# The last chunk of the last projection with its weights as the stationary operand

## The diff under test

The last chunk of ple1 no longer goes through `dense_slot`, `take` and the turn. Its products take 128x128 blocks of w_hi and w_lo as the stationary operand and 64 columns of h3_both as the moving one, into four banks, one for each 128 output columns. The bias, loaded as one row, is multiplied by a row of ones as the first product of each bank. One sigmoid reads the four banks.

```diff
+LAST = ("ple1", CHUNKS - 1)
...
-    if _item[0] != "conv" or _item[1] % KINDS:
+    if (_item[0] != "conv" or _item[1] % KINDS) and _item != LAST:
         TURNS_AFTER.setdefault(UNIT[_item, SPC - 1] + TAIL_LAG, []).append(_item)
...
+                if s == FIRST["bout"]:
+                    sp.dma_start(bias_row[0:1], A["last_bias"]).then_inc(bias_loaded, 16)
...
+            def last_bias():
+                pe.wait_ge(bias_loaded, 16)
+                for i in range(PER):
+                    pe.matmul(banks[:, LAST_BANK + i, 0:OWN], bias_row[0:1, i * P:(i + 1) * P], ones[0:1, 0:OWN],
+                              start=True, stop=False)
+
+            def last_slot(q):
+                s = slot_of(*LAST, q)
+                pe.wait_ge(weights_split, s + 1)
+                for b in range(KPS):
+                    k = q * KPS + b
+                    if b and s == SLOTS - 1:
+                        pe.wait_ge(weights_split, s + b + 1)
+                    for i in range(PER):
+                        dst, at = banks[:, LAST_BANK + i, 0:OWN], b * CHUNK + i * P
+                        still_hi, still_lo = w_hi[:, s % RING, at:at + P], w_lo[:, s % RING, at:at + P]
+                        pe.matmul(dst, still_hi, h3_both[:, k, 0:OWN], start=False, stop=False)
+                        pe.matmul(dst, still_hi, h3_both[:, k, OWN:], start=False, stop=False)
+                        mm = pe.matmul(dst, still_lo, h3_both[:, k, 0:OWN], start=False, stop=k == KT - 1)
+                mm.then_inc(weights_used, 1)
...
-                dense_slot(stage, c, q, DENSE[stage] + c, still, 2 * OWN if both_halves(item) else TOK)
+                if item == LAST:
+                    if q == 0:
+                        last_bias()
+                    last_slot(q)
+                else:
+                    dense_slot(stage, c, q, DENSE[stage] + c, still, 2 * OWN if both_halves(item) else TOK)
...
-                if u and u <= len(UNITS) and UNITS[u - 1][1] == SPC - 1:
+                if u and u < len(UNITS) and UNITS[u - 1][1] == SPC - 1:
                     take(UNITS[u - 1][0])
...
+            act.wait_ge(weights_used, SLOTS)
+            act.wait_ge(out_ready, CHUNKS - 1)
+            act.activation(sigmoid[:, :, 0:OWN], banks[:, LAST_BANK:LAST_BANK + PER, 0:OWN], ACT.Sigmoid).then_inc(
+                sigmoid_done, 1)
...
+            j = own_tiles(LAST[1])
+            dve.wait_ge(sigmoid_done, 2 * CHUNKS)
+            step(dve.tensor_tensor(work[:, 0, :, 0:OWN], sigmoid[:, :, 0:OWN], eT[:, j, HALO:], ALU.mult))
+            dve.wait_ge(stored[LAST[1] % 2], 16)
+            dve.tensor_tensor(out_sb[:, LAST[1] % 2], work[:, 0, :, 0:OWN], h3[:, j, :], ALU.add).then_inc(out_ready, 1)
```

More of the change, by code:

```diff
@@ L269, in build @@
              ("h2", [P, KT, TOK], F32), ("u_both", [P, KT, 2 * OWN], F32R), ("work", [P, 4, PER, TOK], F32),
-             ("gate_c", [P, CHUNK], F32)],
+             ("gate_c", [P, CHUNK], F32), ("bias_row", [P, CHUNK], F32)],
             [("gap", EARLY_A), ("early_a", [P, 2, SLOT], F32), ("gap", EARLY_GAP), ("early_b", [P, 2, SLOT], F32)])
@@ L322, in build @@
         work, gate_c, conv_out, gate_T = (B[n] for n in ("work", "gate_c", "conv_out", "gate_T"))
+        bias_row = B["bias_row"]
         t_nat, out_sb, h2_sq = O["t_nat"], O["out_sb"], O["h2_sq"]
         banks = ctx.enter_context(nc.psum_tensor("banks", [P, 8, 512], F32))
-        K_BANK, SUMS_BANK, S_BANK, U_BANK, IDLE_BANK, E_BANK = 4, 5, 6, 4, 4, 4
+        K_BANK, SUMS_BANK, S_BANK, U_BANK, IDLE_BANK, E_BANK, LAST_BANK = 4, 5, 6, 4, 4, 4, 4
         STAT_COL = 300
@@ L366, in build @@
         conv_product, out_ready = sems("conv_product", "out_ready")
+        bias_loaded = sem("bias_loaded")
         stored = [sem(f"stored{i}") for i in range(2)]
@@ L1589, in _layout @@
     shared["w_conv"] = _slots(np.concatenate([c, hid, gate, b], axis=2).reshape(D, KINDS * D))
+    shared["last_bias"] = a["ple_b_gate"][1][None, (CHUNKS - 1) * CHUNK:]
     shared = {k: np.ascontiguousarray(v) for k, v in shared.items()}
```

## The program it belongs to

```python
def reference(x, p, positions, ...):
    h = x
    for i in range(DEPTH):
        u = rmsnorm(h, norm_g[i])
        ...
        h = h + y
        e = rmsnorm(p[i] @ ple_w_proj[i], ple_norm_g[i])
        h = h + jax.nn.sigmoid(h @ ple_w_gate[i] + ple_b_gate[i]) * e
    return h
```

## The kernel as it stood

| what | before |
|---|---|
| time, median of 3 runs | 690.5 us (688.7 to 702.46) |
| profiled execution, span of its slowest core | 690.9 us |
| TensorE busy | 630.3 us, 91%, 3364 products |
| weight loads of TensorE busy | 463.9 us, 67% |
| VectorE busy | 527.5 us, 76% |
| ScalarE busy | 473.0 us, 68% |
| chain of waits, by engine | TensorE 56%, VectorE 17%, DMA 15%, ScalarE 8% |
| HBM read | 183.41 MB, 266 GB/s over the span |

### Profiler output for the unedited kernel

How to read it: one execution, slowest core, us unless ns; L and a number is a source line. 1 busy time by engine, 2 the same in 40 slices (tenths; PEclk the granted TensorE clock), 3 DMA queues, 4 the chain that set the end, 5 groups by cost and what they waited for, 6 DMA issues and landing times.

```text
span 690.9 us, 8614 instructions; the slowest of 8 cores (681.4 to 690.9 us)
## 1 busy us (share of the span) xinstructions
PE 630.3 (91%) x3364; PEld 463.9 (67%) x3364; DVE 527.5 (76%) x544; ACT 473.0 (68%) x523; POOL 88.0 (13%) x96
## 2 busy tenths in 40 slices
PE   6979999998999999999999997899998998788685
PEld 6979656666888888866656555666666666565454
DVE  2586888777455545678987998888989888889876
ACT  4546777795565655697667776767667677966675
POOL 2858110002100100010000640000000000000000
PEclk9978999997999999999999999998988989999999
DMA  8586589997111115679999999999999999999993
GB/s 251 162 241 244 192 283 328 317 294 240 62 62 62 62 62 183 174 265 312 341 347 345 341 331 341 333 344 340 334 338 344 343 343 327 344 341 338 347 327 98
DMA packets 29029, 184.50 MB, mean 267 GB/s; under 512 B 3195, under 2 KB 3963, under 8 KB 8637
## 3 DMA queue, kind: packets, MB, share of 16 engines
q1 hardware_dynamic: 28480, 183.51, 79.7%
q10 hardware_dynamic: 509, 0.43, 0.2%
HBM read 183.41 MB, written 0.52 MB: 266 GB/s over the span
## 4 chain that ended last, share of the span: by engine, by line
PE 56%; DVE 17%; DMA 15%; ACT 8%; issue 3%; POOL 1%; SPq 0%; ACTq 0%; DVEq 0%; POOLq 0%
PE banks L508 15%; PE banks L510 14%; PE banks L509 14%; DVE w_lo L1178 11%; DMA w_raw<-in_w_ple 7%; ACT w_hi L890 6%; DMA w_raw<-in_w_bout 6%; PE banks L686 3%; DMA w_raw<-in_w_ckv 3%; PE banks L566 2%; PE banks L657 2%; PE banks L567 2%; PE banks L828 1%; PE banks L674 1%; PE banks L675 1%
## 5 line engine op out<-in xcount | busy, mean ns | idle before, releaser
L1178 DVE TENSOR_TENSOR w_lo<-w_raw,w_hi 128x2048 fp32r<-128x2048 f32 (+2 forms) x119 | 261.0, 2205 | 60.1 <-ACT w_hi L890 59.1
L890 ACT ACTIVATE w_hi<-w_raw 128x2048 fp32r<-128x2048 f32 (+2 forms) x119 | 217.7, 1834 | 63.5 <-PE banks L510 32.6
L566 PE MATMUL banks<-w_hi,u_both 128*128 128x512 f32 x192 | 81.5, 425 | 24.5 <-DVE w_lo L1178 24.1
L567 PE MATMUL banks<-w_lo,u_both 128*128 128x512 f32 x192 | 78.2, 407 | 0.0
L1178 DVE TENSOR_TENSOR w_lo<-early_b,w_hi 128x2048 fp32r<-128x2048 f32 x28 | 63.7, 2288 | 10.6 <-ACT w_hi L890 10.6
L1178 DVE TENSOR_TENSOR w_lo<-early_a,w_hi 128x2048 fp32r<-128x2048 f32 x28 | 63.7, 2288 | 6.5 <-ACT w_hi L890 6.3
L890 ACT ACTIVATE w_hi<-early_a 128x2048 fp32r<-128x2048 f32 x28 | 53.4, 1914 | 21.8 <-PE banks L510 13.4
L566 PEld LDWEIGHTS banks<-w_hi,u_both 128*128 128x128 f32 x192 | 37.5, 195 | 42.7 <-DVE w_lo L1178 20.7
L890 ACT ACTIVATE w_hi<-early_b 128x2048 fp32r<-128x2048 f32 x28 | 53.4, 1911 | 17.5 <-PE banks L510 9.8
L508 PE MATMUL banks<-w_hi,u_hi 128*66 128x512 f32 x128 | 52.7, 412 | 1.3 <-DVE w_lo L1178 1.3
L509 PE MATMUL banks<-w_lo,u_hi 128*66 128x512 f32 x128 | 52.6, 411 | 0.0
(11 more groups left out here) (267 smaller groups left out, 1370.6 us busy)
## 6 DMA issues: line engine op xcount, KB each, us to landing
w_raw<-in_w_conv SPq DMA_DIRECT2D x35, 1024.0 KB, 10.9
w_raw<-in_w_ple SPq DMA_DIRECT2D x20, 1024.0 KB, 16.8
w_raw<-in_w_gate SPq DMA_DIRECT2D x16, 1024.0 KB, 7.3
early_b<-in_w_conv SPq DMA_DIRECT2D x15, 1024.0 KB, 11.2
early_a<-in_w_conv SPq DMA_DIRECT2D x14, 1024.0 KB, 10.8
w_raw<-in_w_bout SPq DMA_DIRECT2D x9, 1024.0 KB, 20.5
w_raw<-in_w_aout SPq DMA_DIRECT2D x8, 1024.0 KB, 5.5
w_raw<-in_w_kv SPq DMA_DIRECT2D x7, 1024.0 KB, 8.3
```

The lines of the kernel that those rows point to most:

```text
L566: pe.matmul(dst, still[0][:, k, :], mh, start=k == 0, stop=False)
L567: mm = pe.matmul(dst, still[0][:, k, :], ml, start=False, stop=k == KT - 1)
L890: act.activation(w_hi[:, s % RING, 0:WIDTH[s]], raw_slot(s), ACT.Copy).then_inc(weights_hi, 1)
L1178: dve.tensor_tensor(w_lo[:, s % RING, 0:WIDTH[s]], raw_slot(s), f32(w_hi[:, s % RING, 0:WIDTH[s]]), ALU.subtract).then_inc(weights_split, 1)
```

## A guess before measuring

The prediction took TensorE, paced by 192 weight loads, to bound the last chunk: its last product ends 12.1 us later, 2.4 us are saved behind it, so +9.7 on 690.5 gives 700 us, range 696.5 to 703.5.

## Measured

Run time went up by 4.1%.

| what | before | after |
|---|---|---|
| time, median of the undisturbed runs of this comparison | 689.6 us (688.7, 690.5) | 718.45 us (718.03 to 718.71) |
| ratio after to before | | 1.0413, interval 1.0386 to 1.0439 |
| profiled execution, span of its slowest core | 690.9 us | 716.6 us |
| TensorE busy | 630.3 us | 655.1 us |
| products | 3364 | 3524 |

The kernel is 4.1% slower. The table and the ratio leave out executions in which a part of the cores ran longer, at a lower granted clock, than the others.

What follows compares the result with a forecast made beforehand.

Steps and rivals of the forecast that it cites:

- the price of a product: Last chunk: each 64-column product, paced by its own 128x128 weight load, costs 0.107 to 0.11 us; 5.2 us a block.
- A falling clock: Last chunk: a TensorE clock that falls in a denser last stretch would add a few us above the sum.
- The loads set the pace: Last chunk: 64 columns cannot cover a 128-wide load; 192 products run from 675.2 to 696.9, ending 12.1 us later.
- The arrival of the weight blocks no longer counts: Last chunk: its four weight blocks were waited for before; at 5.2 us of products a block, their arrival stops counting.
- 2.4 us are saved behind the last product: Kernel end: from last product to final sum 0.95 us instead of 3.3, with copy, turning products and three sigmoids gone.
- The strongest way to the other side: Last chunk: 128-wide loads keep a 0.06 us pace, a block takes 2.9 us, and the time is 691 us.
- The range, 696.5 to 703.5 us: Whole kernel: range around the predicted 700 us, with a 0.84 chance of a time within 2% of before.

## Afterwards

### Why the prediction missed

**Forecast: slower by 9.7 us, 700 us. Measured: 718.45 us, 28.9 us over the 689.6 of the kernel before.** The direction was right. The step that failed is the price of a product, 0.107 to 0.11 us for the whole chunk (the last 512 output columns of the last projection, four blocks of weights). It holds only at TensorE's 2.4 GHz, and the chunk ran at 1.2: a product cost 0.213 us. A falling clock was named in the prediction as a few us and put at nothing in its sum; it cost 20 us.

**The main cause.** The change replaces 32 products of 512 columns by 192 of 64 columns, each with its own 128-column weight load. Two things follow, and both are lost time:

- *The loads set the pace.* At full clock a product costs a load, 0.11 us, and the chunk is 22.5 us long instead of 9.7 (675.18 to 684.83 before). This was in the prediction, with 21.7 us for the chunk, and is nearly right: two cores of a kernel whose products move 128 columns kept the full clock and took 22.5 us. The pace was 0.112 us there, and 0.111 in the change on a core before its clock fell. It costs about 13 us.
- *The products take TensorE's clock down to half and keep it there.* The granted clock was 0.50 from soon after the chunk's start (0.2 to 3.4 us) to its end on all eight cores, products stood 0.213 us apart, and the chunk took 42.6 us on the slowest core (670.42 to 713.03), 39.9 to 42.7 over all. On the slowest core that is 20 us more, and it is what the prediction lacked.

That the 64 columns are to blame, and neither the waits for weights nor the load on the chip, is shown by padding the products with columns that nobody reads. With 256 columns a product, the same 192 loads and four times the columns, the chunk took 23.8 to 25.4 us and the clock was 1.00 through most of it; four cores lost it near the start and had it back some microseconds later. With 64 columns in the first two weight blocks and 256 in the last two, everything else the same as with 256 throughout, the clock fell on all eight cores and came back to 1.00 only behind the switch; with the two halves the other way round it was 1.00 at the start of the first narrow block and fell to 0.50 in it on all eight. TensorE was busy without a gap on both sides of either switch.

**The sum, from the two profiled executions.** Chunk: 42.6 - 9.65 = +33.0 us. From the last product's end to the end of the span: 716.6 - 713.03 = 3.6 us against 690.9 - 684.83 = 6.1, so -2.5. First product of the chunk: 670.4 against 675.2, -4.8. That difference stood already in the block ahead of the chunk (666.4 against 671.0), before any product of the change, and the clocks differed in the stages ahead: 0.84 to 0.96 before, 0.91 to 1.00 after, from 400 to 560 us. Together +25.7, the difference of the two spans. The device times differ by 28.9 us; the other 3 us are not accounted for by these two executions.

**Point by point.**

- *The arrival of the weight blocks no longer counts, TensorE is the limit.* Right: no idle time is left on TensorE in the chunk, and the weights had all arrived by 676 us. Before, TensorE waited 2.02 us ahead of the first block and 0.80 ahead of the second, not ahead of all four, as the prediction has it.
- *2.4 us are saved behind the last product.* Right: 0.92 us from there to the final sum instead of 3.3, and 2.5 us less to the end of the span. The copy out of the bank, the products that turn the result, and four sigmoids became one sigmoid of 0.39 us.
- *A clock that falls would add a few us.* The right mechanism, named with the wrong size and left out of the sum. It was 20 us. The mistake was to take the fall for a short one. In the kernel before it is short: on core 6 the clock was 0.57 from 668 to 672 us and 1.00 in the next 4 us, while products of 512 columns followed one another. With the new products it did not come back on any core.
- *The strongest way to the other side: loads of 128 columns every 0.06 us, like those of 66 columns, and 691 us.* It did not come: in no trace did two loads of 128 columns follow each other by less than 0.107 us. For 66 columns the 0.06 us is the mean of the stream around the two starts cited, which are 0.07 us apart themselves.
- *The range, 696.5 to 703.5 us.* It was drawn around one clock. With the measured pace of the other level the same sum gives 192 x 0.213 + 1.7 for the turn of the chunk before (eight short products, 0.85 us at full clock) = 42.6 us for the chunk instead of 21.7, which puts the time at about 721 us.

The Trainium skill, page "TensorE: Matmul & The Clock Gate", section "LDWEIGHTS (loading the stationary operand)", puts a load at its columns divided by 1.2, in ns, an estimated 107 ns for 128 columns; the traces agree nearly at full clock (0.112 us from load to load), and at half clock the runs show 0.213 us, twice the estimate. Its section "Part 1: The HAM clock gate (the "warmup" mystery)" says that the clock follows how busy TensorE has been. For idle time the runs agree in part: in the kernel before, four cores lost the clock about 1 us behind a wait of 2.0 us, and the four others had the same wait and kept it. Read by the busy share of the profile, the rule would have given full clock and the 700 us of the forecast. The measurement decides: TensorE was busy for 4.00 of every 4 us, loads as well, at 0.50.

**What stays open.** Only 64, 128 and 256 columns a product were tried, always behind loads of 128 columns, so the runs do not say where between 64 and 256 the turn lies, or whether narrower loads would move it. Why six cores lost the clock with 128 columns and two kept it was not settled. In the change it is open, core by core, whether the stretch ahead or the narrow products brought the clock down first; that the narrow ones kept it down is shown. The two kernels with a switch were each executed once, on all eight cores. That the same change at full clock would take about 700 us is worked out from the chunk of 22.5 us; no run had the whole change at full clock.

### What to carry to other kernels

Turning a projection so that the weights are the stationary operand trades the turning of the result for a weight load of 128 columns per product; with 64 tokens per core, 9.7 us of products became 22.5 us even at full clock, to save 2.5 us at the end. Price such a stretch at both clock levels before believing it. Look for a stretch in which the loads are full and few columns move, and don't take "TensorE is busy without a gap" for a promise of 2.4 GHz: here padding each product to 256 columns, which nobody reads, made the chunk about 16 us shorter (medians of the eight cores: 40.9 and 24.6 us). It did not rescue the change: the padded kernel was still 2.2% slower than the kernel before (interval 1.4 to 3.0%).

### What the runs showed of the hardware

- A queue that never emptied ran at half clock for 40 us. With 64 columns a product the clock fell and did not return on any of the eight cores; with 256 it fell on four and returned while the chunk ran.
- With 128 columns a product both levels lasted. Two of eight cores held 1.00 for the whole chunk (37 to 39 loads in 4 us), six fell and stayed at 0.50 (20 to 21), with the same instructions. Cores of one execution so ended 27 us apart (690.2 and 717.1 us).
- At half clock the load-bound pace was 0.213 us, 1.9 times the 0.112 us of full clock, so weight loads follow the granted clock too.
- With 64 columns a product behind a dense stretch at 1.00, and no wait, the clock fell to 0.50 on all eight cores, 3.0 to 4.6 us behind the first such product; with 256 columns behind a stretch at 0.50 it was back at 1.00 on all eight, 2.1 to 5.1 us behind the first.
- One sigmoid over 256 elements that reads four banks took 0.39 us; four over 64 elements, each with its own bias, took 0.93 us together.
